# A four-layer gMLP and attention trunk: mixer steps placed later, sums of h on VectorE, transfers of h on GpSimd's queue

**Trace summary.** The page is one execution under the profiler, slowest core; times in us unless marked ns, Lnnn a source line. Parts: engine busy times, 40 slices in busy tenths (PEclk is TensorE's granted clock), DMA queues, the critical chain, the costliest instruction groups (busy, mean ns, idle before and its releaser), DMA issues.

```text
span 4169.5 us, 60487 instructions; the slowest of 8 cores (4151.0 to 4169.5 us)
## 1 busy us (share of the span) xinstructions
PE 3300.7 (79%) x17968; PEld 1553.3 (37%) x17968; DVE 1900.4 (46%) x4406; ACT 1413.0 (34%) x2399; POOL 471.0 (11%) x400
## 2 busy tenths in 40 slices
PE   3696979798897989796775976867869787786877
PEld 1243434343343434343332433423434343343433
DVE  2443444444444444442443543544456554545641
ACT  1322232323223232323432523424335253433521
POOL 1111111120201111120011010020010200101021
PEclk8898989999999999998997988988979999998998
DMA  9498676777757576677747647656645353544433
GB/s 199 109 208 214 170 194 175 198 187 188 207 155 193 157 204 174 182 183 153 183 129 153 195 110 175 184 133 160 169 149 168 116 185 117 178 137 157 164 107 109
DMA packets 252040, 690.74 MB, mean 166 GB/s; under 512 B 78608, under 2 KB 112656, under 8 KB 249616
## 3 DMA queue, kind: packets, MB, share of 16 engines
q1 hardware_dynamic: 240816, 594.06, 47.1%
q0 software_dynamic: 10912, 92.81, 14.9%
HBM read 699.81 MB, written 140.59 MB: 202 GB/s over the span
## 4 chain that ended last, share of the span: by engine, by line
PE 56%; DMA 17%; DVE 8%; issue 7%; ACT 4%; POOL 4%; SPq 1%; DVEq 1%; ACTq 0%; POOLq 0%
PE PS L675 31%; PE PS L702 18%; DMA h_kept<-h 5%; DMA v_kept<-U 3%; PE PS L790 3%; DMA h<-h_kept 2%; POOL h L644 2%; PE PS L805 2%; POOL h L645 2%; PE PS L710 2%; ACT junk L816 2%; DVE stat L926 2%; ACT hs L844 2%; DMA xslot<-w_half 1%; DMA xslot<-w 1%
## 5 line engine op out<-in xcount | busy, mean ns | idle before, releaser
L675 PE MATMUL PS<-hnM,mslot 128*128 128x512 bf16 x4608 | 1086.8, 388 | 27.7 <-DVE pnt L1057 21.0
L702 PE MATMUL PS<-mslot,hidT 128*128 128x512 bf16 x4608 | 1084.8, 389 | 8.7 <-DMA mslot<-w 6.6
L675 PEld LDWEIGHTS PS<-hnM,mslot 128*128 128x128 bf16 x4608 | 452.8, 100 | 572.8 <-issue 90.5
L702 PEld LDWEIGHTS PS<-mslot,hidT 128*128 128x128 bf16 x4608 | 452.0, 100 | 526.3 <-issue 54.3
L1092 DVE TENSOR_TENSOR U<-PS,U 128x512 f32<-128x512 f32 (+3 forms) x1024 | 452.2, 484 | 347.9 <-PE PS L790 242.2
L911 ACT ACTIVATE U<-U 128x512 bf16<-128x512 f32 x640 | 399.6, 630 | 453.2 <-DVE U L1092 416.5
L867 ACT ACTIVATE rtmp<-PS 128x512 bf16<-128x512 f32 x576 | 340.4, 594 | 563.9 <-PE PS L675 400.4
L675 PE MATMUL PS<-xslot,actT 128*128 128x512 bf16 x1472 | 384.3, 422 | 170.2 <-DVE pnt L1017 94.8
L1023 DVE TENSOR_TENSOR hidT<-rtmp 128x512 bf16<-128x512 bf16 x576 | 300.2, 530 | 340.7 <-ACT rtmp L867 328.7
L710 PE MATMUL PS<-identb,hs 128*128 128x128 bf16 x1184 | 108.3, 248 | 430.6 <-ACT hs L844 429.7
L816 ACT ACTIVATE junk<-PS 128x512 bf16<-128x512 f32 (+1 forms) x216 | 158.9, 736 | 664.0 <-PE PS L675 379.4
(11 more groups left out here) (66 smaller groups left out, 2296.7 us busy)
## 6 DMA issues: line engine op xcount, KB each, us to landing
mslot<-w_half SPq DMA_DIRECT2D x544, 512.0 KB, 5.6
xslot<-w_half SPq DMA_DIRECT2D x212, 512.0 KB, 6.6
w_half<-w POOLq DMA_DIRECT2D x132, 512.0 KB, 7.8
U<-rb SPq DMA_DIRECT2D x64, 640.0 KB, 6.0
h_kept<-h SPq DMA_DIRECT2D x56, 512.0 KB, 6.4
h<-h_kept SPq DMA_DIRECT2D x56, 512.0 KB, 7.8
U<-v_kept SPq DMA_DIRECT2D x128, 130.0 KB, 5.7
mslot<-w POOLq DMA_DIRECT2D x32, 512.0 KB, 11.2
```

The costliest lines, as they stand in the source:

```text
L675: i = pe.matmul(out, lhsT=lhs(kc), rhs=rhs(kc), start=(kc == 0), stop=(kc == 7))
L702: i = pe.matmul(bank(b), lhsT=hidT[:, j, tcol(t)], rhs=w[:, jj % 4, :], start=(j == 0), stop=(j == 31))
```

**Starting point.**

- time, median of 3 (range): 4153.08 us (4151.43 to 4471.72)
- profiled execution: its time, span of the core shown: 4171.7 us, 4169.5 us
- TensorE matmul busy: 3300.7 us (79%)
- VectorE, ScalarE, GpSimd busy: 1900.4 (46%), 1413.0 (34%), 471.0 us (11%)
- mean granted TensorE clock of that core: 0.915 of full speed
- SyncE's queues (hardware): share of 16 engines: 47.1%
- GpSimd's queue (software): share of 16 engines: 14.9%

**Task.**

```python
def block(h, layer):                        # layers 0, 1: gMLP; layers 2, 3: attention
    m = mixer(rms_norm(h, g[0]))
    h = h + rms_norm(m, g[1])
    f = square(relu(rms_norm(h, g[2]) @ w_up)) @ w_down      # 1024 -> 4096 -> 1024
    return h + rms_norm(f, g[3])

def gmlp(h):                                # blocks of 128 frames, 8 groups of channels
    u, v = split(gelu(h @ w_in))
    v = layer_norm(v)
    return (u * (w_masked @ v + b)) @ w_out

def attention(h):                           # 16 heads of 64; keys: own chunk and 8 before it
    q = h @ w_q
    s = q @ k_band * 0.125 + relative_bias  # k, v once, from h after layer 1, for both layers
    return (softmax(s) @ v_band) @ w_o
```

**Modification.** The mixer of the next item starts at MLP step 13.5 instead of 10 and its body ends at 44.5 to 46; the last norms get positions of their own, 3.2 steps from tile to tile, where before all was spread evenly up to 63.5. The closing of an item and the loads of h come later too. The sums into h (padd, fadd) go from GpSimd to VectorE, in one operation with the scaling; a root of one column takes six operations instead of eight, and the first norm takes its roots one tile at a time. All loads and stores of h are issued from GpSimd's queue. The group's own values stay in SBUF (vown), stored in two pieces, not four times two, and in layer 3 loaded in one. The ring of relu results has three places instead of two.

```diff
-NHS, NPT, NSTMP, NREL = 3, 4, 2, 2
+NHS, NPT, NSTMP, NREL = 3, 4, 2, 3
...
 def closing_steps(k):
     out = [(0.1, ("frs", k))]
     for t in range(4):
-        at = 0.3 + 1.0 * t
-        out += [(at, ("fin", k, t)), (at + 0.3, ("fadd", k, t)), (at + 2.0, ("sth", k, t))]
+        at = 0.6 + 1.4 * t
+        out += [(at, ("fin", k, t)), (at + 3.0, ("sth", k, t))]
         if k + 2 < len(ITEMS):
-            out.append((at + 4.2, ("ldh", HALO if k == 8 else k + 2, t)))
+            out.append((at + 6.5, ("ldh", HALO if k == 8 else k + 2, t)))
     return out
 
 
-def norm_in(k):
-    out = [(("sq", "x", k, 0), 0.3), (("sq", "x", k, 1), 0.5), (("rs", "x", k, 0), 0.3), (("sq", "x", k, 2), 0.3),
-           (("sq", "x", k, 3), 0.3), (("hs", "x", k, 0), 0.4), (("rs", "x", k, 1), 0.2), (("hs", "x", k, 1), 0.2),
-           (("tr", "x", k, 0), 0.3), (("ev", "x", k, 0), 0.2), (("hs", "x", k, 2), 0.3), (("tr", "x", k, 1), 0.3),
-           (("ev", "x", k, 1), 0.2), (("hs", "x", k, 3), 0.3), (("tr", "x", k, 2), 0.3), (("ev", "x", k, 2), 0.2),
-           (("tr", "x", k, 3), 0.3), (("ev", "x", k, 3), 0.9)]
+def norm_in(k, at):
+
+    steps = [(0.0, "sq", 0), (0.3, "rs", 0), (1.0, "sq", 1), (1.3, "rs", 1), (1.6, "hs", 0), (2.4, "sq", 2), (2.7, "rs", 2),
+             (2.9, "hs", 1), (3.2, "tr", 0), (3.3, "ev", 0), (3.8, "sq", 3), (4.1, "rs", 3), (4.3, "hs", 2), (4.6, "tr", 1),
+             (4.7, "ev", 1), (5.5, "hs", 3), (5.8, "tr", 2), (5.9, "ev", 2), (7.0, "tr", 3), (7.1, "ev", 3)]
+    return [(at + d, (kind, "x", k, t)) for d, kind, t in steps]
+
+
+def norm_out(k, at, apart):
+
+    out = []
+    for t in range(4):
+        a = at + apart * t
+        out += [(a, ("out", k, t)), (a + 0.1, ("psq", k, t)), (a + 0.7, ("pmul", k, t)), (a + 1.0, ("prs", k, t)),
+                (a + 1.3, ("padd", k, t)), (a + 1.8, ("sq", "n", k, t)), (a + 2.4, ("rs", "n", k, t)), (a + 3.5, ("hs", "n", k, t)),
+                (a + 4.5, ("tr", "n", k, t)), (a + 4.6, ("ev", "n", k, t))]
...
+def gmlp_steps(k, start, last):
+    l, g = where(k)
+    out = [(start, ("ws", k))] if g == 0 else []
+    out += norm_in(k, start)
...
+    for t in range(4):
+        x += [(("gate", k, t), 0.2), (("gmul", k, t), 0.3)]
+    return out + spread(x, start + 7.8, last) + norm_out(k, last + 0.3, 3.2)
...
-                x.append((("stv", k, (4 * s + t - 1) // 4, (t - 1) % 4), 0.0))
-    return x + [(("stv", k, 1, 3), 0.0)]
-
-
-def halo_steps():
+        x.append((("stv", k, s), 0.0))
...
+def halo_steps(start, end):
     k = HALO
-    x = [(("binit",), 0.0)] + norm_in(k)
-    x += [(("ldh", 10, t), 0.0) for t in range(4)]
-    x += value_steps(k)
+    out = [(start, ("binit",))] + norm_in(k, start)
+    out += [(start + (2.0, 3.2, 4.6, 5.8)[t], ("ldh", 10, t)) for t in range(4)]
...
+def attention_steps(k, start, last):
     l, g = where(k)
-    x = norm_in(k)
+    at = start if k > 10 else 24.7
+    out = [(at, ("ldp", k, 0)), (at, ("ldp", k, 1))] + norm_in(k, start)
+    if l == 3:
+        out = [(start - 1.0, ("ldv", k))] + out
     if g == 1:
-        x = [(("gains", k), 0.0)] + x
-    if l == 2:
-        x += value_steps(k)
-    x += [(("ldp", k, 0), 0.0), (("ldp", k, 1), 0.0), (("q", k, 0), 0.2)]
+        out = [(start, ("gains", k))] + out
+    x = value_steps(k) if l == 2 else []
...
-    x += [(("turn", k, t), 0.3) for t in range(4)]
-    x.append((("rest", k), 1.5))
-    return x + norm_out(k, lambda t: [])
-
-
-def mixer_steps(k):
-    x = gmlp_steps(k) if where(k)[0] < 2 else attention_steps(k)
-    return halo_steps() + x if k == 10 else x
-
-
-def spread(steps, first, end):
-    whole = sum(gap for _, gap in steps)
-    out, at = [], 0.0
-    for step, gap in steps:
-        out.append((first + (end - first) * at / whole, step))
-        at += gap
-    return out
+    out += spread(x, start + 7.8, last)
+    out += [(last + 0.1, ("turn", k, t)) for t in range(4)]
+    return out + norm_out(k, last + 2.5, 3.2)
...
+def mixer_steps(k, start):
+    if where(k)[0] < 2:
+        return gmlp_steps(k, start, 46.0)
+    if k == 10:
+        return halo_steps(start - 1.0, 24.5) + attention_steps(k, 21.5, 45.5)
+    return attention_steps(k, start, 44.5)
...
-            steps += spread(mixer_steps(k + 1), 10.0 if k else 2.0, 63.5)
+            steps += mixer_steps(k + 1, 13.5 if k else 2.0)
...
-        if step[0] == "start":
-            plan += [("xld", n) for n in range(XRING)]
-        if step == ("u", 0, 4):
-            plan += [("mld", n) for n in range(MRING)]
+        if raw[at - 1] == ("ldh", 0, 3):
+            plan += [("xld", n) for n in range(XRING)] + [("mld", 0), ("mld", 1)]
...
-    VAp = [U[:, 2048 + i * 1040:3088 + i * 1040].rearrange("p (w d) -> p w d", w=8) for i in range(2)]
-    vst = [U[:, 4128 + i * 520:4648 + i * 520].rearrange("p (h d) -> p h d", h=8) for i in range(4)]
-    Rbp = [U[:, 6208 + i * 2560:8768 + i * 2560].bitcast(F32).rearrange("p (h x) -> p h x", h=2) for i in range(2)]
-    qT = [[U[:, 11328 + (2 * i + j) * 512:11840 + (2 * i + j) * 512] for j in range(2)] for i in range(2)]
-    PT = [U[:, 13376 + i * 512:13888 + i * 512] for i in range(NPT)]
-    stmp = [U[:, 15424 + i * 1024:16448 + i * 1024].bitcast(F32) for i in range(NSTMP)]
-    ob = U[:, 17472:21568].rearrange("p (t d) -> p t d", t=4)
+    VPp = [U[:, 2048 + i * 520:2568 + i * 520].rearrange("p (w d) -> p w d", w=4) for i in range(2)]
+    vown = U[:, 3088:7248].rearrange("p (a t d) -> p a t d", a=8, t=4)
...
-        if step[0] in ("tr", "v", "u", "vv") or (step[0] == "k" and step[1] == HALO):
+        if step[:2] == ("tr", "n"):
+            single[step] = ROW_BANKS[step[3] % 2]
+        elif step[0] in ("tr", "v", "u", "vv") or (step[0] == "k" and step[1] == HALO):
...
-                if kind == "ldh":
-                    _, k, t = step
-                    l, g = where(k)
-                    b = hbuf(k)
-                    if k > 1 and k != 10:
-                        sp.wait_ge(h_out[b][t], 16 * stores[b][t])
-                    if k == 10:
-                        sp.wait_ge(*a_hs.at("x", HALO, t))
-                    src = (x_d if l == 0 else h_d)[g * 512 + t * 128:g * 512 + (t + 1) * 128, :]
-                    sp.dma_start(out=H[b][:, t, :], in_=src).then_inc(h_in[b][t], 16)
-                if kind == "sth":
-                    _, k, t = step
-                    l, g = where(k)
-                    b = hbuf(k)
-                    sp.wait_ge(*g_fadd.at(k, t))
-                    if l < 3:
-                        dst = h_d[g * 512 + t * 128:g * 512 + (t + 1) * 128, :]
-                    else:
-                        dst = out_d[(g - 1) * 512 + t * 128:(g - 1) * 512 + (t + 1) * 128, :]
-                    sp.dma_start(out=dst, in_=H[b][:, t, :]).then_inc(h_out[b][t], 16)
-                    stores[b][t] += 1
...
-                    _, k, s, t = step
+                    _, k, s = step
                     g = where(k)[1]
-                    sp.wait_ge(*a_vv.at(k, s, t))
-                    sp.dma_start(out=v_d[g, 4 * s:4 * s + 4, :, t, :].rearrange("a p c -> p a c"),
-                                 in_=vst[t].rearrange("p (a two) d -> p a (two d)", a=4)).then_inc(v_out[t], 16)
-                    v_stores[t] += 1
+                    sp.wait_ge(*a_vv.at(k, s, 3))
+                    if k == 10:
+                        sp.wait_ge(*d_set.at("ones"))
+                    sp.dma_start(out=v_d[g, :, 4 * s:4 * s + 4, :], in_=vown[:, 4 * s:4 * s + 4, :, :].rearrange("p a t d -> p a (t d)")
+                                 ).then_inc(v_out[s], 16)
+                if kind == "ldv":
+                    k = step[1]
+                    sp.wait_ge(*p_V.at(k - 1, 79))
+                    sp.dma_start(out=vown.rearrange("p a t d -> p a (t d)"), in_=v_d[where(k)[1]]).then_inc(m_vown, 16)
...
-                    sp.dma_start(out=VAp[b][:, 0:4, :], in_=v_d[g - 1, p]).then_inc(m_va[b], 16)
-                    sp.dma_start(out=VAp[b][:, 4:8, :], in_=v_d[g, p]).then_inc(m_va[b], 16)
+                    sp.dma_start(out=VPp[b].rearrange("p w d -> p (w d)"), in_=v_d[g - 1, :, p, :]).then_inc(m_va[b], 16)
...
+                if kind == "ldh":
+                    _, k, t = step
+                    l, g = where(k)
+                    b = hbuf(k)
+                    if k > 1 and k != 10:
+                        pool.wait_ge(h_out[b][t], 16 * stores[b][t])
+                    if k == 10:
+                        pool.wait_ge(*a_hs.at("x", HALO, t))
+                    src = (x_d if l == 0 else h_d)[g * 512 + t * 128:g * 512 + (t + 1) * 128, :]
+                    pool.dma_start(out=H[b][:, t, :], in_=src).then_inc(h_in[b][t], 16)
+                if kind == "sth":
+                    _, k, t = step
+                    l, g = where(k)
+                    b = hbuf(k)
+                    pool.wait_ge(*d_fadd.at(k, t))
+                    if l < 3:
+                        dst = h_d[g * 512 + t * 128:g * 512 + (t + 1) * 128, :]
```

(149 more changed lines are left out.)

97 lines of the change are left out of this document (32 added, 65 removed).

**Outcome.** The kernel now needs 8.8% less time.

| | before | after |
|---|---|---|
| all runs beside each other | 4151.4 to 4481.2 us | 3783.5 to 4195.4 us, median 3828.8 us |
| ratio, 95% interval | 1 | 0.9123 (0.9073 to 0.9174) |
| profiled execution, span | 4169.5 us | 3791.5 us |
| TensorE busy; idle (span less busy) | 3300.7; 868.8 us | 3215.9; 575.6 us |
| mean granted clock of that core | 0.915 | 0.962 |

The ratio puts the new kernel at 0.9123 x 4153.1 = 3789 us. In the profiled spans 378.0 us went: 293.2 us of TensorE's idle time and 84.8 us of its busy time, for the same 17968 matmuls.

What follows compares the result with a forecast made beforehand. The prediction took TensorE to bound the kernel, with 869 us idle in holes. About 320 us and another 110 saved, less 80 us back in attention, gave net about 350 us: 3800 us, range 3670 to 3960.

Steps and rivals of the forecast that it cites:

- TensorE's holes bound the kernel, and the transposes' wait for the scaled copy is the largest: Whole kernel: TensorE idle 869 of 4169.5 us; its largest wait, transposes for ScalarE's scaled copy hs, 429.7 us in 64 waits.
- Three quarters of that wait, about 320 us, would go: After output tiles and at item starts: about 320 of the transposes' 429.7 us wait for ScalarE's scaled copy would go.
- 110 us from other waits: TensorE's waits for weights, for the banks of the MLP and for VectorE's scaling: another 110 us would go.
- Denser attention costs 80 us: Attention: TensorE waits more often for the bias add and the exponential, 10 us in each of eight items, 80 us back.
- the 37 of the forecast: Attention: its 80 score steps ran beside some 37 MLP steps before, and would run beside about 23 after.
- No change from the clock: Granted clock, 0.96 in the gMLP stretch and 0.93 in the attention stretch before: no change expected from it.
- Sums on VectorE, which has room: Sums, 1.28 + 1.22 us a tile on GpSimd, move to VectorE, busy only 103.28 and 122.50 of 225 us.
- h's transfers off SyncE's queue free the weight loads: SyncE's queue: h's stores and loads no longer hold up weight loads there; no separate size given.
- The other side: h's transfers queue on GpSimd, h arrives after step 13.5, dense attention stalls: 4250 us; slower by over 2% had chance 0.03.

**Why the prediction was right, and which of its terms were not.**

The kernel takes 0.9123 of its time (0.9073 to 0.9174), 3789 us by that ratio and 3828.8 us as the median of its runs; 3800 us were forecast, from 4153. **The main cause is the positions in the plan**: the mixer of the next item starts later and is finished early enough that each output tile's chain of norms has 4.5 MLP steps under it, where the plan before left 2.5 to 4.1 in attention. Put on top of everything else that the change carries besides its three named parts (positions, sums on VectorE, h on GpSimd's queue), and with the sums and the queue as before, the new positions alone took the ratio from 0.970 to 0.918, 216 us. Going on from the kernel before, one part at a time, the runs give:

```
part                                                       ratio after it   worth
values of the group kept in SBUF, fewer waits on stores        0.9799        -2.0 points
third relu buffer, shorter roots, opening, other buffers       0.970         -1.0
positions                                                      0.918         -5.2
sums into h on VectorE                                         0.8992        -1.9
transfers of h on GpSimd's queue                               0.9123        +1.3
```

The first two ratios, the next two and the last come from three chips, each against the kernel before on it, with intervals of 0.3 to 0.7 points to either side. The shares depend on the order, and steps from one chip to another are less certain than those on one chip. With everything else in place, putting the old positions back gave 0.9459, 3.4 points above the full change. With the old positions, sums and queue together were worth 2.4 points; with the new ones 0.6.

Step by step:

(A period below is the time from the end of one item's MLP to the end of the next one's; the mixer of the following item runs in it.)

- **TensorE's holes bound the kernel, and the transposes' wait for the scaled copy is the largest: right.** TensorE was idle for 868.8 of 4169.5 us, 575.6 of 3791.5 after.
- **Three quarters of that wait, about 320 us, would go: wrong in size.** It fell from 429.7 to 274.9 us, by 155. In the eight attention items it went as expected: an item's first transpose waited 12.6 us before and 2.9 after, on average, and those of the items' ends 91.1 us in all and 23.5 after. In gMLP the ends had never been short of work (11 to 13 MLP steps from a tile's output to its transpose in the plan before), so that next to nothing was to be gained there, and the first transpose of a period still waits 14.9 us where it waited 19.9: at one item's end h's store and load took 14.23 and 16.86 us, one after the other, against 15.67 and 7.06 before, so that h still lands after the mixer's start at step 13.5. The wait for the sums went away and was partly given back by slower transfers: over the kernel a store of h took 13.0 us to land in the median, where it took 6.4, and a load 11.4, where it took 7.8. That is not the queue's doing, since with h on SyncE's queue it was 13.2 and 10.1. At the very start of the kernel one such wait grew from 30.3 to 52.0 us, behind a load of the gMLP's mixing weights (wsT) that landed at 48.3 us instead of 26.1.
- **110 us from other waits: wrong in size, too small.** The wait for VectorE's scaling went from 94.8 to 2.9 us, and the waits for mixer slabs from w_half (25.6 us), for k_kept (44.3) and for the transposed attention output (21.7) went to nothing; those four alone are over 180 us, and all waits but those of the transposes and of the value products fell by 236 us. The forecast left the kept values out altogether. Put alone into the kernel before, they brought 83 us, in the period that also holds the halo's keys and values (344.2 to 319.2) and in those of layer 2.
- **Denser attention costs 80 us: right.** The value products waited 106.5 us for the exponentials and the output bank before and 204.1 us after, 98 more. (The score steps had 39 to 40 MLP steps beside them in the plan before, not the 37 of the forecast, and have 22 to 23 now.) With the old positions put back those waits were 102.7 us again, so they do belong to the positions.
- **No change from the clock: wrong.** TensorE's busy time fell by 84.8 us for the same 17968 matmuls, with the mean granted clock of the core up from 0.915 to 0.962. In an attention stretch of 225 us it rose from 0.93 to 0.99 while busy time rose from 173.97 to 191.08 us. The granted clock is a mean of two levels, 1.2 and 2.4 GHz. In the kernel before it was 0.68 from 60 to 120 us, where TensorE was busy for 18.12 us of 60, and 1.00 from 180 to 240 us, where it was busy for 59.55. The matmuls of the MLP took 379 ns in the main; before the change 352 of its 9216 took over 500 ns, nearly all of them soon after a hole of over 3 us, and after it 220 did. So holes cost twice here: as idle time, and in matmuls at the lower level behind them. The Trainium skill, page "TensorE: Matmul & The Clock Gate", in "Part 1: The HAM clock gate", says that the throttled state is the default and activity releases it. The trace agrees in direction: the kernel with fewer and shorter holes has the higher granted clock.
- **Sums on VectorE, which has room: right.** With sums on GpSimd at the new positions, and h on SyncE, the kernel took 0.918; with sums on VectorE 0.8992. Part of these 1.9 points lies at the very end of the kernel (next point); whether the rest comes from the shorter chain or from VectorE's operations no longer being held up by GpSimd's (last section) was not run apart. VectorE's busy time did not even grow (1900.4 to 1822.3 us), in part because of that.
- **h's transfers off SyncE's queue free the weight loads: so small that the move was a loss.** With h on SyncE TensorE waited 17.9 us for the MLP's slabs from w_half, with h on GpSimd's queue 3.1 us. But put back on SyncE, the full change took 0.8992 (0.892 to 0.9064) instead of 0.9123. With sums on GpSimd, both on one chip, the move to GpSimd's queue took the kernel from 0.918 to 0.9346. Three places in the traces make up the difference between the full change and the same with h on SyncE, 29.4 us of profiled span. Before the end of the first item's MLP it is 9.0 us: VectorE waits for wsT, which stands behind h in GpSimd's queue, and TensorE worked 3.85 us of the first 60, against 12.50 with h on SyncE. In the gMLP periods it is 8.5 us: the one that loads layer 1's wsT took 196.7 us against 180.8, the others 7.4 us less in sum. (VectorE's two waits for wsT are 79.8 us together, against 44.9.) After the last matmul of the MLP it is 11.2 us: GpSimd's closing DRAIN takes 10.5 us and begins only when the last store that it issued has landed. With sums on GpSimd and h on SyncE the same DRAIN stands at the end as well, behind the last sum, 13.1 us long. With sums on GpSimd, moving h to its queue also made attention slower (1612.5 to 1649.4 us in seven periods); that part is not explained. The Trainium skill, page "DMA: Bandwidth & Descriptors", section "Issuing engine by pattern", gives simple loads and stores to Sync; the runs agree, at 1.3 to 1.7 points here.

The sum for idle time was 320 + 110 - 80 = 350 us, and 155 + 236 - 98 = 293 came; the clock, forecast at nothing, brought 85. So the total came out within 1% partly by luck: the first term was too large by 165 us, the second too small by 126, and the 57 us that are missing in the sum nearly cancel against the 85 of the clock. The other side, 4250 us by h arriving late from GpSimd's queue, did not come about: h lands about as late from either queue. That queue did cost about 54 us (1.3 points) and not 450, by what waits behind h in it and by the DRAIN.

What stays open: how the gain of the positions splits between the later start and the early, spaced ending was not run by itself, nor were the buffer, the roots and the opening taken apart. That wsT lands late because of the order of GpSimd's queue (a transfer issued behind others and their waits) is argued from the waits, not isolated.

**What to carry to other kernels.**

Where one stage's work is the filler for another's dependent chains, look at where in the order each link stands before making links faster: give each chain as much filler as it lasts, and pay with denser work where engines pipeline well; in seven periods of attention the new positions alone added 92 us of waits of at most 2.8 us each and took away about 200 us of longer ones. Price a hole of TensorE above its length, since the matmuls after it can run at the lower clock. And before a queue is relieved, ask what already stands in the queue that gets the load, in its opening above all, and what the engine that issues it still has to do at the very end.

**What the runs showed of the hardware.**

GpSimd's sums made VectorE's own operations long, tiny ones too. The first multiplication in each round of a root, on one or two columns, in the kernel before (ns, min/median/max):

```profile
L926 DVE TENSOR_TENSOR stat<-stat x404: 158/160/2555, 27.4 to 4024.4; 128x1 f32<-128x1 f32 x92, 128x2 f32<-128x2 f32 x43
```

And its successor in the kernel after, which does two multiplications in one operation:

```profile
L932 DVE SCALAR_TENSOR_TENSOR stat<-stat x440: 219/219/222, 49.5 to 3648.9; 128x1 f32<-128x1 f32 x147
```

160 ns became 2555 ns at worst, about as long as one of GpSimd's sums into h (2342 ns on average). In the kernel before 53 of the 404 were long; each of these overlapped a sum on GpSimd and ended just behind it, and none of the other 351 overlapped one. The two operations behind it in the root (L927 and L928) never overlapped one and took 164 ns at most. It takes both, sums on GpSimd and a plan that lets them meet: with the old positions and sums on GpSimd the successor took up to 2804 ns, but with the new positions and sums on GpSimd it never overlapped one, and its longest was 222 ns, as in the kernel after.

The square of the MLP took 530 ns on average before and 422 after, 421 with the old positions and sums on VectorE, and 542 with the new positions and sums on GpSimd (h on SyncE): it follows the sums, not the plan. The Trainium skill, page "SBUF — State Buffer", section "Who interferes with whom", says that a VectorE instruction with two inputs in SBUF contends with a GpSimd instruction that reads SBUF. It calls the shared ports an exclusive lock. The trace agrees: the operation above has two inputs in SBUF, and where it met a sum it was held to the end of it.

GpSimd's closing DRAIN took 14.2 us in the kernel before, 10.5 us after, and 11.4 us with h on SyncE. It starts when GpSimd's own last work is done, so the kernel ends some 11 us earlier when GpSimd has nothing to do at the end: 14.5 us from the last MLP matmul to the end of the span, against 25.7.
